# A table of expert slots from one-hot products, and router products inside the output loop

## The diff under test

The table is no longer written to memory and read back. VectorE builds, for each of 16 columns of 128 choices, a one-hot row over the 128 positions of a block and a one-hot row over the 47 blocks times the token number; 16 TensorE products of the two add up to the table in PSUM, from which it is copied to slot_tok. The slot arithmetic around it is rewritten with the expert as the outer index, with counts by a scan along the tiles in place of a running sum. The router product of tile t-2 is issued in turn t of the output loop, in pair[3], and the transposes of that loop all use pair[2]. The gate and up halves of an expert's weights come in one transfer of 4 MB, whose start waits for the end of the up product, and the gate product waits for all of it. The parts that matter:

```diff
             for t in range(NT + 1):
 ...
                 if t >= 1:
                     pe.wait_ge(S("rows_normed"), t + 2 * NT)
-                    if t >= 3:
-                        pe.wait_ge(S("rows_taken"), t - 2 + 2 * NT)
+                    if t >= 2:
+                        pe.wait_ge(S("rows_taken"), t - 1 + 2 * NT)
 ...
+                if t == 2:
+                    pe.wait_ge(S("vectors_in"), 64 + 224)
+                if t >= 2:
+                    router(t - 2)
             slot_done(pe, 3)
             pe.wait_ge(S("rows_taken"), 3 * NT)
+            router(NT - 1).then_inc(once("router_done"), 1)
 ...
-            for t in range(NT):
-                last = products(pair[0][:, t * 36:(t + 1) * 36],
-                                [(regA[:, k, t * P:(t + 1) * P], w_r[:, k]) for k in range(KT)])
-            last.then_inc(once("router_done"), 1)
 ...
-            products(pair[1][:, every], [(tri, Mb[:, 0:NT].rearrange("p t e -> p (t e)")),
-                                         (ones, before[:, 0:NT].rearrange("p t e -> p (t e)"))])
-            last = nc.tensor.matmul(pair[1][:, HALF:HALF + EXPERTS], ones, before[:, NT], start=True, stop=True)
-            last.then_inc(once("ranked"), 1)
+            nc.tensor.matmul(pair[0][:, HALF:HALF + NT * EXPERTS], ones, chosen_f, start=True, stop=True)
+            nc.tensor.matmul(pair[0][:, 0:NT * EXPERTS], trim, chosen_f, start=True, stop=True
+                             ).then_inc(once("ranked"), 1)
+            for g in range(4):
+                pe.wait_ge(S("hot_ready"), g + 1)
+                for r in range(4):
+                    last = nc.tensor.matmul(pair[1][:, 0:BLOCKS], hot[:, 4 * g + r], blk_tok[:, g, r],
+                                            start=(g == 0 and r == 0), stop=(g == 3 and r == 3))
+            last.then_inc(once("table_made"), 1)
 ...
             def up(e, par):
                 n16 = (e // 2) * 16 + 16 if isinstance(e, int) else e * 8 + 16 - 8 * par
                 pe.wait_ge(S("xgt_ready"), e + 1)
+                pe.wait_ge(S(f"w_full{par}0"), n16)
                 for c in range(2):
-                    pe.wait_ge(S(f"w_full{par}{c}"), n16)
 ...
-                for c in range(2):
-                    if waits:
-                        sp.wait_ge(S(("gate_done", "up_done")[c]), freed)
-                    sp.dma_start(slots6[:, par, c].rearrange("p (k n) -> p k n", n=HALF),
-                                 rows_gu[bass.ds(r_gu, D), c * FF:(c + 1) * FF].rearrange("(k p) n -> p k n", p=P)
-                                 ).then_inc(S(f"w_full{par}{c}"), 16)
+                if waits:
+                    sp.wait_ge(S("up_done"), freed)
+                sp.dma_start(slots6[:, par, 0:2].rearrange("p c n -> p (c n)").rearrange("p (k n) -> p k n", n=D),
+                             rows_gu[bass.ds(r_gu, D), :].rearrange("(k p) n -> p k n", p=P)
+                             ).then_inc(S(f"w_full{par}0"), 16)
 ...
-            for t in range(NT):
-                for n in range(2):
-                    nc.gpsimd.indirect_dma_start(
-                        out=tok_dram, out_offset=bass.IndirectOffsetOnAxis(ap=dest_i[n][:, t:t + 1], axis=0),
-                        in_=tok_i[:, t:t + 1], in_offset=None).then_inc(S("tok_moved"), 16)
-            pool.wait_ge(S("tok_moved"), 32 + 32 * NT)
-            pool.dma_start(slot_tok, tok_dram.rearrange("(b p) o -> p (b o)", p=P), allow_slow_non_contiguous=True
-                           ).then_inc(S("tok_moved"), 16)
-            pool.wait_ge(S("tok_moved"), 48 + 32 * NT)
+            pool.wait_ge(S("tok_moved"), 16)
+            pool.wait_ge(once("slots_known"), nth("slots_known", 1))
 ...
+            for par in range(2):
+                nc.gpsimd.indirect_dma_start(
+                    out=xg[par], out_offset=None, in_=h3_dram,
+                    in_offset=bass.IndirectOffsetOnAxis(ap=slot_tok[:, par:par + 1], axis=0)).then_inc(S(f"xg_full{par}"), 16)
 ...
+            nc.vector.tensor_tensor_scan(upto.rearrange("p e t -> p (e t)"), not_first.rearrange("p e t -> p (e t)"),
+                                         pair[0][:, HALF:HALF + NT * EXPERTS], 0.0, ALU.mult, ALU.add)
 ...
+            after(tt, M, M, rt.rearrange("p e t -> p t e").unsqueeze(1).broadcast_to([P, 2, NT, EXPERTS]), ALU.mult)
+            after(nc.vector.tensor_reduce, place["d"].rearrange("p (n t) -> p n t", n=2), M, AX.X, ALU.add)
 ...
+            for g in range(4):
+                c = slice(4 * g, 4 * g + 4)
+                tt(blk_hot[:, g], const("iota", BLOCKS).unsqueeze(1).broadcast_to([P, 4, BLOCKS]),
+                   place["blk"][:, c].unsqueeze(2).broadcast_to([P, 4, BLOCKS]), ALU.is_equal)
+                after(tt, hot[:, c], iota_mid.unsqueeze(1).broadcast_to([P, 4, P]),
+                      place["pos"][:, c].unsqueeze(2).broadcast_to([P, 4, P]), ALU.is_equal)
+                tt(blk_tok[:, g], blk_hot[:, g],
+                   const("token")[:, 4 * (g % 2):4 * (g % 2) + 4].unsqueeze(2).broadcast_to([P, 4, BLOCKS]), ALU.mult
+                   ).then_inc(S("hot_ready"), 1)
 ...
+            v.wait_ge(once("table_made"), nth("table_made", 1))
+            nc.vector.tensor_copy(slot_tok, pair[1][:, 0:BLOCKS]).then_inc(once("slots_known"), 1)
```

More of the change, by code:

```diff
@@ L341, in program, with const @@
         logit = pr("logit", [P, NT, 36])
[L342 to L346, removed]
+        CONSTS = {"iota": (P, 1, 0, 0), "less_100": (8, 1, -100, 0), "full": (8, P, P, 0),
+                  "past": (EXPERTS, -P, P * (EXPERTS - 1), 0),
+                  "first": (EXPERTS, P, 0, 0), "token": (NT, P, 0, 1)}
+        const_i = pr("const_i", [P, sum(c[0] for c in CONSTS.values())], I32)
+        const_f = pr("const_f", [P, sum(c[0] for c in CONSTS.values())])
+        iota_mid = pr("iota_mid", [P, P])
+        first_mid = pr("first_mid", [P, EXPERTS])
+        trim = pr("trim", [P, P])
+        not_first = pr("not_first", [P, EXPERTS, NT])
+        def const(name, n=None):
+            at_ = sum(CONSTS[c][0] for c in list(CONSTS)[:list(CONSTS).index(name)])
+            return const_f[:, at_:at_ + (CONSTS[name][0] if n is None else n)]
         pr = area(S0)
@@ L351, in program @@
         big = pr("big", [P, NT, GROUPS, 8])
[L352 to L357, removed]
+        M = pr("M", [P, 2, NT, EXPERTS])
+        Mb = pr("Mb", [P, EXPERTS, NT])
+        upto = pr("upto", [P, EXPERTS, NT])
+        over7 = pr("over7", [P, EXPERTS, 7])
+        rank = pr("rank", [P, EXPERTS, NT])
+        rt = pr("rt", [P, EXPERTS, NT])
+        place = {n: pr("place_" + n, [P, 2 * NT]) for n in ("d", "blk", "pos", "at")}
+        ce = {n: pr("ce_" + n, [P, EXPERTS]) for n in ("ov", "end", "off")}
         oj = pr("oj", [P, OVER + 1, EXPERTS])
@@ L360, in program @@
         assert pr.pos[0] <= TOP - 1024
+        hot = at("hot", [P, 2 * NT, P], B0 + 16384)
+        blk_hot = at("blk_hot", [P, 4, 4, BLOCKS], B0 + 24576)
+        blk_tok = at("blk_tok", [P, 4, 4, BLOCKS], B0 + 24576 + 4096)
         slots6 = at("slots6", [P, 2, 3, SLOT], RING)
@@ L582, in _ @@
                     sp.wait_ge(S("down_done"), before)
[L583 to L586, removed]
+                    sp.dma_start(slots6[:, 0, 0:2].rearrange("p c n -> p (c n)").rearrange("p (k n) -> p k n", n=D),
+                                 I["w_gate_up_2"][0].rearrange("e k n -> (e k) n")[bass.ds(r_gu, D), :]
+                                 .rearrange("(k p) n -> p k n", p=P)).then_inc(S("o_w_full"), 16)
                     sp.dma_start(slots6[:, 0, 2].rearrange("p (k n) -> p k n", n=D),
@@ L674, in _ @@
             pool.wait_ge(S("co_taken"), 8)
-            nc.gpsimd.iota(iota_i, pattern=[[1, EXPERTS]], base=0, channel_multiplier=0)
-            nc.gpsimd.iota(tok_i, pattern=[[P, NT]], base=0, channel_multiplier=1)
-            nc.gpsimd.memset(zero_i, 0)
+            c0 = 0
+            for width, step, start, by_row in CONSTS.values():
+                nc.gpsimd.iota(const_i[:, c0:c0 + width], pattern=[[step, width]], base=start,
+                               channel_multiplier=by_row)
+                c0 += width
+            nc.gpsimd.memset(not_first.rearrange("p e t -> p (e t)"), 1.0)
             pool.drain()
-            nc.gpsimd.tensor_copy(iota_f, iota_i)
-            nc.gpsimd.affine_select(out=tri, in_=ones, compare_op=ALU.is_gt, fill=0.0, base=0,
+            nc.gpsimd.tensor_copy(const_f, const_i)
+            nc.gpsimd.memset(not_first[:, :, 0:1], 0.0)
+            nc.gpsimd.affine_select(out=trim, in_=zeros[:, 0:P], compare_op=ALU.is_gt, fill=-1.0, base=0,
                                     pattern=[[1, P]], channel_multiplier=-1).then_inc(once("route_consts"), 1)
[L683 to L687, removed]
-            for t in range(NT):
-                for n in range(2):
-                    nc.gpsimd.indirect_dma_start(
-                        out=tok_dram, out_offset=bass.IndirectOffsetOnAxis(ap=dest_i[n][:, t:t + 1], axis=0),
```

(116 more changed lines are left out.)

23 lines of the change are left out of this document (5 added, 18 removed).

## The program it belongs to

```python
def hierarchical_moe(h, w_group, b_group, w_router, b_router, w_gate_up, w_down):
    ...
    gp = jax.nn.softmax((hf @ w_group).astype(jnp.float32) + b_group.astype(jnp.float32), axis=-1)
    gval, gidx = lax.top_k(gp, 1)
    el = ((hf @ w_router).astype(jnp.float32) + b_router.astype(jnp.float32))
    el = el.reshape(n, N_GROUPS, EXPERTS_PER_GROUP)
    el = jnp.take_along_axis(el, gidx[:, :, None], axis=1)[:, 0]
    ev, eidx = lax.top_k(el, TOP_K)
    ew = jax.nn.softmax(ev, axis=-1) * gval
    expert_id = (gidx * EXPERTS_PER_GROUP + eidx).reshape(-1)
    token_id = jnp.repeat(jnp.arange(n, dtype=jnp.int32), TOP_K)
    ...
    buf_tok = jnp.full((p_rows,), n, jnp.int32).at[dest].set(token_id[order])
    ...
    xs = h_pad[buf_tok].reshape(n_blk, EXPERT_BLOCK, d)

    def expert_block(args):
        xb, e = args
        gu = xb @ w_gate_up[e]
        return (jax.nn.silu(gu[:, :EXPERT_FF]) * gu[:, EXPERT_FF:]) @ w_down[e]

    ys = lax.map(expert_block, (xs, blk_e)).reshape(p_rows, d)
    out = jnp.zeros((n + 1, d), ys.dtype).at[buf_tok].add(ys * buf_w[:, None].astype(ys.dtype))
```

## The kernel as it stood

| | |
|---|---|
| time, median of three | 3162.82 us |
| profiled execution, its own time | 3160.5 us |
| span of the profile | 3158.7 us |
| TensorE products busy | 2881.8 us (91%) |
| VectorE busy | 1101.7 us (35%) |
| mean granted TensorE clock | 0.952 |
| granted clock from 2240 to 2308 us (output product) | 0.99 |
| granted clock from 2317.5 to 2345 us (router) | 0.50 |
| granted clock from 2368 to 2404.7 us (scatter, read-back, first gather) | 0.50 |
| TensorE busy from 2500 to 3110 us (experts) | 609.1 of 610 us |
| DMA share, same stretch | 0.91 |

### Profiler output for the unedited kernel

How to read it: one execution, slowest core, us unless ns; L and a number is a source line. 1 busy time by engine, 2 the same in 40 slices (tenths; PEclk the granted TensorE clock), 3 DMA queues, 4 the chain that set the end, 5 groups by cost and what they waited for, 6 DMA issues and landing times.

```text
span 3158.7 us, 25317 instructions
## 1 busy us (share of the span) xinstructions
PE 2881.8 (91%) x8587; PEld 1441.3 (46%) x8587; DVE 1101.7 (35%) x2156; ACT 587.0 (19%) x1219; POOL 218.7 (7%) x205
## 2 busy tenths in 40 slices
PE   8999988889999999998998899998864999999994
PEld 5333444334444455555554444444452444444442
DVE  4876434524320013555555312323440111111113
ACT  1111021024320013443343300013300000000000
POOL 3333001200000000000000000000002000000002
PEclk9899998999999999999999999998967999999997
DMA  5001101121210010000000052120252899998997
GB/s 161 34 0 41 66 1 54 60 56 40 84 53 20 0 44 20 21 21 21 20 27 27 1 206 80 67 80 1 102 220 83 320 335 338 328 346 328 333 333 284
DMA packets 183635, 367.72 MB, mean 116 GB/s; under 512 B 10517, under 2 KB 58001, under 8 KB 183537
## 3 DMA queue, kind: packets, MB, share of 16 engines
q1 hardware_dynamic: 168000, 315.54, 28.4%
q0 software_dynamic: 10928, 34.21, 3.2%
q10 hardware_dynamic: 4608, 16.78, 1.3%
HBM read 320.86 MB, written 45.65 MB: 116 GB/s over the span
## 4 chain that ended last, share of the span: by engine, by line
PE 68%; DVE 13%; issue 9%; ACT 3%; DVEq 2%; POOL 2%; DMA 1%; POOLq 1%; SPq 0%; ACTq 0%
PE psum L179 61%; DVE ho_mx L1749 2%; ACT e L1588 2%; DVEq L1748 2%; DVE wmix L1749 1%; PE psum L860 1%; DVE wmix L2184 1%; PE psum L987 1%; PE psum L1347 1%; PE psum L814 1%; POOLq L664 1%; POOL xr L665 1%; DVE qkv L1749 1%; DVE qkv L2155 1%; DVE hs_ss L2151 1%
## 5 line engine op out<-in xcount | busy, mean ns | idle before, releaser
L179 PE MATMUL psum<-regA,ring 128*128 128x512 f32 x1536 | 681.8, 603 | 9.8 <-issue 5.7
L179 PEld LDWEIGHTS psum<-regA,ring 128*128 128x128 f32 x1536 | 294.6, 194 | 384.5 <-issue 382.4
L179 PE MATMUL psum<-ring,regA 128*128 128x384 f32 (+1 forms) x1280 | 461.9, 518 | 2.8 <-DVE regC L1749 1.4
L179 PE MATMUL psum<-slots,xgT 128*128 128x512 f32 x1024 | 448.2, 596 | 1.4 <-DVE xgT L2384 1.4
L179 PEld LDWEIGHTS psum<-ring,regA 128*128 128x128 f32 x1280 | 244.4, 195 | 196.4 <-issue 73.6
L179 PEld LDWEIGHTS psum<-slots,xgT 128*128 128x128 f32 x1024 | 193.3, 191 | 233.5 <-issue 231.7
L179 PE MATMUL psum<-slots,aT 128*128 128x512 f32 x512 | 225.1, 592 | 0.9 <-DVE aT L2398 0.9
L179 PE MATMUL psum<-regB,ring 128*128 128x512 f32 x512 | 221.5, 592 | 0.6 <-issue 0.6
L2384 DVE TENSOR_TENSOR xgT<-psum,cols 128x1024 f32<-128x1024 f32 x32 | 39.2, 1225 | 470.7 <-PE psum L1347 417.2
L179 PEld LDWEIGHTS psum<-regB,ring 128*128 128x128 f32 x512 | 97.1, 190 | 123.7 <-issue 123.7
L179 PEld LDWEIGHTS psum<-slots,aT 128*128 128x128 f32 x512 | 94.9, 190 | 108.7 <-issue 108.7
(11 more groups left out here) (479 smaller groups left out, 2656.4 us busy)
## 6 DMA issues: line engine op xcount, KB each, us to landing
slots<-in_w_gate_up_dram SPq DMA_DIRECT2D x64, 2048.0 KB, 14.6
slots<-in_w_down_dram SPq DMA_DIRECT2D x32, 2048.0 KB, 9.8
ring<-in_w_in_dram SPq DMA_DIRECT2D x40, 512.0 KB, 5.9
ring<-in_w_in_dram SPq DMA_DIRECT2D x8, 2048.0 KB
y_scratch<-ys ACTq DMA_DIRECT2D x32, 512.0 KB, 8.6
x_scratch<-xr SPq DMA_DIRECT2D x24, 512.0 KB, 2.6
ring<-in_w_out_dram SPq DMA_DIRECT2D x4, 2048.0 KB
xr<-x_scratch SPq DMA_DIRECT2D x16, 512.0 KB, 4.0
```

The lines of the kernel that those rows point to most:

```text
L179: last = nc.tensor.matmul(o, l, r, start=(n == 0), stop=(n == len(terms) - 1))
```

## Measured

The kernel now needs 1.4% less time.

The kernel after takes 3123.45 us (median of four runs, 3119.51 to 3123.94) against 3162.8 us for the kernel before in the same comparison; the ratio is 0.9862 with a 95% interval of 0.9849 to 0.9876. The profiled execution of after took 3123.94 us, its span is 3122.0 us.

The account below looks back on a forecast made before the run. The prediction took one serial path between output product and experts, not throughput, as the bound; savings of 24.5 us (table), 14 us (router) and 4 us (selection, rank product) sum to 42.5 us, giving 3120 us, range 3108 to 3134.

Parts of the forecast that it names:

- Everything on this path reaches the end: Between output product and experts: what this path loses or gains ends at the kernel's end, 32 experts keeping TensorE busy.
- The table: From the ranks to the first expert: scatters, read-back and index copy replaced by one-hot tiles, 45 to 20.5 us.
- the placement arithmetic: Arithmetic after the ranks, ahead of the one-hot tiles: stays near 7 us.
- the one-hot tiles, table products and copy: Before the first gather: four groups at 1.55 us, 6.2 us in all, plus 2 us for last products and copy.
- the first gather: Last step ahead of the first expert: stays near 5 us.
- The router: Router products, 27.52 us at granted clock 0.50, moved between output products at full clock: 14 us saved.
- five of them: Router products of five tiles in the output loop, each half of 3.44 us, lengthen it by 8.8 us.
- The two tiles behind the wait: Router products of two tiles remaining behind the wait for the last normalised tile: about 5 us.
- Shorter selection and one rank product less: VectorE's selection without running sum, two waits moved behind it, and one rank product fewer: 4 us saved.
- The merged weight load just fits: Expert loop: one gate and up transfer should just fit, DMA engines having idled about 1 us before each expert.
- The strongest way to slower: Merged load doesn't fit: some 2 us exposed in each of 30 experts (60 us), 3180 us; chance of slower 0.04.

## Review

### Why the prediction was right

The main cause: at the handover to the experts the kernel was bound by one serial path, and the change shortened it from 143.34 to 102.38 us, by 40.96 us. Two parts carry it. With the table alone put back through memory the stretch from the ranks to the first gather took 37.20 us in place of 16.45: the one-hot table is worth 20.75 us. With the router products alone put back behind the output loop the stretch from the loop to the first expert took 115.40 us in place of 102.38: their place is worth 13.0 us. The rest is 3.8 us from a shorter selection and one rank product less, and 3.4 us from the slot arithmetic and the index copy that no longer precedes the first gather; these two are read from comparing traces, and the 3.4 us is what the table leaves of its stretch. The sum of the four is 40.95 us.

- *Everything on this path reaches the end.* It held: from the first expert to the end it took 753.99 us before and 754.51 after.
- *The table, 24.5 us saved from the ranks to the first expert, with 20.5 us left.* Measured 24.2 saved and 20.9 left. The parts that it was added up from (7, 6.2, 2 and 5 us) give 20.2 and not 20.5. Inside, the placement arithmetic was given 7 us and took 6.9; the one-hot tiles, table products and copy 8.2 and took 8.7; the first gather 5 and took 5.3. The split of the 8.2 was off: a group of tiles took VectorE 1.29 us and not 1.55, and behind the first group it was not VectorE that set the pace but TensorE, at a granted clock of 0.50 and 0.22 us for each of the two records that the trace has of a product.
- *The router, 14 us saved.* Measured 13.0. In the loop a tile cost 1.79 us, five of them 8.9 us where 8.8 was forecast (five times half of 3.44 us is 8.6). The two tiles behind the wait were put at 5 us and took 7.2: the clock fell in the wait of 3.6 us for the last normalised tile, and they ran at half speed to the end. This is the term that was mis-sized most; 5 us lies between their price at full clock (3.4) and at half (6.9). That the saving was still 13.0 is in part luck. By these prices alone it is 27.5 - 8.9 - 7.2 = 11.4 us; 1.5 us more came from something that the sum did not have, most of it from one wait. Before, TensorE stood still for 1.32 us between the last transposes and the router products, waiting for the tile that they had turned; now the router products of the tile ahead of it fill that wait.
- *Shorter selection and one rank product less, 4 us.* Measured 3.8.
- *The merged weight load just fits.* It held: TensorE was busy for 610 of 610 us in the expert loop, and with two transfers put back alone the ratio to the kernel before was 0.9863 beside 0.9862. The strongest way to slower, an exposed load in each expert, did not happen, with about 2 us to spare between landing and product. A merged load keeps the DMA engines busy for less of the time (0.87 in place of 0.91) for the same 334 GB/s, and nothing waits for it.
- *3120 us.* Measured 3123.45 (ratio 0.9862, 0.9849 to 0.9876), inside the range of 3108 to 3134. The sum of the terms, 42.5 us, was 1.5 us above the 40.96 us of the traces; the rest lies within the scatter of the early stages, which moved by 7.6 us between two executions of the unchanged kernel.

One part of the reasoning held only as far as it was used: that a router product is cheap at full clock and that the clock falls in a pause. When the router products of seven tiles were issued in one row with no pause ahead of them, the first ran at full speed, then the granted clock fell to 0.50 with TensorE busy all the time, and the stretch took 4.0 us longer than with the products spread over the loop.

On the cost of the indirect writes, the Trainium skill ("DMA: Bandwidth & Descriptors", on the anatomy of a DMA issued by GpSimd) gives a fixed 2.0 us and the bytes at 436 GB/s. The trace of the kernel before agrees for the small ones, 2.1 us from issue to landing; with the table alone put back it was 2.8 us. For a gather of 512 KB an estimate by that page is 3.2 us, and the trace has 4.6, which decides. The price of sixteen in a row lay elsewhere: in the 1.26 us from one issue to the next on GpSimd.

### What to carry to other kernels

Many small indirect writes cost their issue on GpSimd one after another, here 20 us for sixteen, and a read-back through memory another 9 us; where the table is small, one-hot tiles and a few matrix products build it in 9 us on chip. Narrow products on TensorE belong between wide ones, one portion per turn: in a block of their own they ran at half speed behind a pause, and fell to half speed without one. To judge a change of some tens of microseconds in a program of thousands, cut the traces at events that both have: the stretch of the change repeated within 0.1 us where the whole program moved by several.

### What the runs showed of the hardware

- The granted clock fell from 0.97 to 0.50 during an unbroken row of router products of 36 columns, with TensorE busy for every microsecond of it; the eight products of one tile between output products of 512 columns left it at 1.00. In the kernel before, 27.52 us of them behind a wait stayed at 0.50 to the end. Each of the two records that the trace has of a router product took 0.11 us at full clock and 0.22 at half.
- Gate and up weights in one transfer, with twice as long a contiguous piece of a row, moved at about 417 GB/s within a load where two transfers moved at about 387, and the DMA share fell from 0.91 to 0.87 for the same bytes.
- The span up to the output loop differed by 7.6 us between two executions of one program (2261.37 and 2268.95 us; the chip may have been another), while the 143 us behind it repeated within 0.03 us.
